# Two attention stages joined into one, first operands of a stage loaded under its predecessor, and the last head pair gated in quarters

### What does this kernel compute?

```
layer 0:  u = rms_norm(h);  cq, ckv, kr, g_a, q_b, k_b, v_b, g_b = split(u @ w_in)
          o_a = mla_attention(...)           # 8 heads, q and k of 96, v of 64, chunk-causal mask
          o_b = chunk_rel_attention(...)     # 8 heads of 64, band of 9 chunks of 64 keys, relative bias
          h += concat(o_a * silu(g_a), o_b * silu(g_b)) @ w_out
layer 1:  u = rms_norm(h);  q, k, v, g, f = split(u @ fox_w_in)
          o = softmax(q k^T / 8 + cum(log_sigmoid(f))_q - cum_k, causal) @ v     # 16 heads of 64
          h += (o * silu(g)) @ fox_w_out
after each layer:  h += (p[i] @ pe_w[i]) * sigmoid(rms_norm(h) @ pe_gate_w[i])
```

### What does the change do?

The MLA and chunked stages become one stage of 16 heads, with the mask, the bias and the row counts chosen by head. A buffer `area` is shared by the weight parts of projection stages and by q, k and the high part of the transposed probabilities of attention stages; `w_raw` is shared too. Near the end of a projection stage the q and k of the next stage's first head are loaded, and near the end of an attention stage the next stage's first weights. The last pair is gated for 256 queries at a time, inside the pipeline's loop. The first unit of a projection waits for its weights by quarters.

```diff
+    def load_qk(sync, kind, b, qs, ks, extra, come):
+        q, k, qx, kx = (qk_area[:, b, n, :] for n in range(4))
+        if kind == "mla":
+            pairs = [(q[0:QK], qs[0]), (k[0:QK], ks[0]), (qx[0:QK], qs[1]), (kx[0:QK], ks[1])]
...
+        for dst, src in pairs:
+            sync.dma_start(dst.bitcast(F32), src).then_inc(come, 16)
...
         def act_hi(self, act, c):
             for part, k in enumerate(self.parts(c)):
-                if c == 0:
+                if c == 0 and self.early:
+                    act.wait_ge(pre_w, self.early)
+                elif c == 0:
                     act.wait_ge(self.first[part], 16)
...
+                        if what == "e" and n == first_of[NCH - 1] + 1:
+                            sync.wait_ge(summed, wt.over_at[NCH - 2])
+                            sync.wait_ge(wt.lo_done, wt.count(NCH - 1))
+                            for i in range(4):
+                                sync.wait_ge(stored[i], 16 * sum(stores[i:outs_at["e", n]:4]))
+                            load_qk(sync, "mla", 0, s_mq[:, 0], s_mk[:, 0], None, pre_qk)
...
-    def stage_attention(kind, heads, first_pair, q_of, k_of, v_of, g_of, extra_of):
+    def stage_attention(tag, kinds, q_of, k_of, v_of, g_of, extra_of, pre_value, w_next):
...
                     for hd in range(heads):
-                        load_qk(hd)
-                        if chk:
+                        if hd > 0:
+                            wait(sync, scored, NT * (hd - 1))
+                            load_qk(sync, kinds[hd], hd % 2, q_of(hd), k_of(hd), extra_of(hd) if fox else None, in_qk[hd % 2])
+                        if kinds[hd] == "chk":
                             load_extra(hd)
                         load_v(hd)
                         if hd % 2 == 0:
                             load_gate(hd // 2)
+                    sync.dma_start(w_raw[:, 0:KD * 256].rearrange("q (k n) -> q k n", k=KD),
+                                   w_next[:, 0:256].rearrange("(k q) n -> q k n", q=P)).then_inc(pre_w, 16)
...
-                        if t == 0:
-                            pe.wait_ge(in_qk[b], 16 * QKDMA * (hd // 2 + 1))
-                            if fox and hd < 2:
+                        if s == 0:
+                            pe.wait_ge(pre_qk, pre_value)
+                            if fox:
                                 pe.wait_ge(ones, 1)
-                        wait(pe, maxed if chk else exped, s - 1)
+                        elif t == 0:
+                            pe.wait_ge(in_qk[b], qk_at[hd])
+                        if s >= 2:
+                            pe.wait_ge(maxed if is_chk[s - 2] else exped, s - 1)
...
+                    def gate_last(u):
+                        m, cols = NPAIR - 1, slice(2 * u * P, 2 * (u + 1) * P)
...
+                        nc.vector.tensor_tensor(gi[:, cols], gate[:, m % 2, cols], far[:, m % 2, u, 1, :], ALU.mult)\
+                            .then_inc(last_gi, 1)
+                        dve.wait_ge(last_gi, u + 1)
+                        dve.wait_ge(o_done, NU * (heads - 1) + u + 1)
+                        nc.vector.tensor_tensor(o[:, m % 2, cols], o[:, m % 2, cols], gi[:, cols], ALU.mult)\
+                            .then_inc(last_gated, 1)
+                    def give_last(u):
...
+                        dve.wait_ge(last_hi, u + 1)
+                        nc.vector.tensor_tensor(a_lo[:, m, cols], o[:, m % 2, cols], a_hi[:, m, cols].bitcast(F32), ALU.subtract)
...
+            wt = Weights(sp, (KD + KP) * 256, table, early=16 * (layer + 1))
...
-                    wt.load(sync, 0)
                     load_h(0)
...
+                        if more and what == "e" and n == first_of[NCH - 1] + 1:
...
+                            load_qk(sync, "fox", 0, f_q[:, 0], f_k[:, 0], s_cum[0], pre_qk)
...
                         for k in range(kt):
+                            if by_parts and k % 2 == 0:
+                                pe.wait_ge(wt.lo_done, k // 2 + 1)
...
-        stage_attention("mla", HEADS, 0, split_head(s_mq), split_head(s_mk), part(s_v), part(pairs_g), None)
-        stage_attention("chk", HEADS, HEADS // 2, split_head(s_q), split_head(s_k), part(s_v, HEADS),
-                        part(pairs_g, HEADS // 2), part(s_bias))
+        stage_attention("ab", ["mla"] * HEADS + ["chk"] * HEADS,
...
```

More of the change, by code:

```diff
@@ L117, in build, with __init__ @@
     CHK_Q, CHK_K, FOX_Q, FOX_K, MLA_Q, MLA_K = range(6)
-    class Weights:
[L122 to L126, removed]
+    area = G.sb("area", [P, 12 * S], F32R)
+    w_raw = G.sb("w_raw", [P, 3 * S])
+    pre_qk, pre_w = G.sem("pre_qk"), G.sem("pre_w")
+    qk_area = area[:, 0:8 * S].rearrange("r (b i n) -> r b i n", b=2, i=4)
+    QK_LOADS = {"mla": 4, "chk": 5, "fox": 7}
+    def load_qk(sync, kind, b, qs, ks, extra, come):
+        q, k, qx, kx = (qk_area[:, b, n, :] for n in range(4))
+        if kind == "mla":
+            pairs = [(q[0:QK], qs[0]), (k[0:QK], ks[0]), (qx[0:QK], qs[1]), (kx[0:QK], ks[1])]
+        else:
+            pairs = [(q[0:64], qs[0]), (k[0:64], ks[0]), (q[64:P], qs[0]), (k[64:P], ks[1]), (qx[0:64], qs[1])]
+        if kind == "fox":
+            pairs += [(kx[0:64], ks[0]), (kx[64:67], extra)]
+        for dst, src in pairs:
+            sync.dma_start(dst.bitcast(F32), src).then_inc(come, 16)
+    class Weights:
+        def __init__(self, sp, cap, table, early=0):
+            self.table, self.early = table, early
+            self.raw = w_raw[:, 0:cap]
+            self.hi = [area[:, n * cap:(n + 1) * cap] for n in (0, 2)]
+            self.lo = [area[:, n * cap:(n + 1) * cap] for n in (1, 3)]
             self.first = [sp.sem(f"w_first{n}") for n in range(4)]
@@ L178, in dve_lo @@
                 dve.wait_ge(self.hi_done, part + 1 if c == 0 else self.count(c))
-                nc.vector.tensor_tensor(self.view(self.lo[:, c % 2], c)[:, k, :], self.view(self.raw, c)[:, k, :],
-                                        self.view(self.hi[:, c % 2], c)[:, k, :].bitcast(F32), ALU.subtract)\
+                nc.vector.tensor_tensor(self.view(self.lo[c % 2], c)[:, k, :], self.view(self.raw, c)[:, k, :],
+                                        self.view(self.hi[c % 2], c)[:, k, :].bitcast(F32), ALU.subtract)\
                     .then_inc(self.lo_done, 1)
@@ L186, in halves @@
         def halves(self, c):
-            return self.view(self.hi[:, c % 2], c), self.view(self.lo[:, c % 2], c)
+            return self.view(self.hi[c % 2], c), self.view(self.lo[c % 2], c)
     def small_of_v(slot, small):
@@ L871, in stage_ab, with lowest, turned @@
             sp.end()
-    def stage_attention(kind, heads, first_pair, q_of, k_of, v_of, g_of, extra_of):
-        mla, chk, fox = (kind == k for k in ("mla", "chk", "fox"))
+    def stage_attention(tag, kinds, q_of, k_of, v_of, g_of, extra_of, pre_value, w_next):
         NT = ST
         NU = NT // 2
+        heads = len(kinds)
         NPAIR = heads // 2
         TILES = NT * heads
[L882 to L888, removed]
+        fox = kinds[0] == "fox"
+        is_chk = [kinds[s // NT] == "chk" for s in range(TILES)]
+        first_chk = kinds.index("chk") if "chk" in kinds else heads
+        def lowest(s):
+            return max(0, s % NT - BAND // P + 1) if is_chk[s] else 0
+        def turned(s):
+            js = list(range(lowest(s), s % NT + 1))
             cut = (len(js) + 1) // 2 if len(js) > 4 else 4
             return [js[n:n + cut] for n in range(0, len(js), cut)]
-        BEFORE = [sum(len(turned(t)) for t in range(n)) for n in range(NT + 1)]
+        BEFORE = [0]
+        for s in range(TILES):
+            BEFORE.append(BEFORE[-1] + len(turned(s)))
         def piece(s):
-            return BEFORE[NT] * (s // NT) + BEFORE[s % NT]
+            return BEFORE[s]
+        qk_at, counts = {}, [0, 0]
+        for hd in range(1, heads):
+            counts[hd % 2] += 16 * QK_LOADS[kinds[hd]]
+            qk_at[hd] = counts[hd % 2]
         def in_units(rows):
@@ L901, in stage_attention @@
         with ExitStack() as st:
[L902 to L910, removed]
+            sp = Space(st, tag)
+            q, k, qx, kx = (qk_area[:, :, n, :] for n in range(4))
+            far = sp.sb("far", [P, 2, NU, 2, 2 * P])
+            prob = sp.sb("prob", [P, 3, S])
+            extra = None if fox else sp.sb("extra", [P, 2, BAND])
             v = sp.sb("v", [P, 2, ST, P], F32R)
@@ L914, in stage_attention @@
             o = sp.sb("o", [P, 2, S])
[L915 to L918, removed]
+            pt_hi = area[:, 8 * S:12 * S].rearrange("q (u j n) -> q u j n", u=2, j=S // P)
+            pt_lo = sp.sb("pt_lo", [P, 2, S // P, 2 * P], F32R)
             neg_max = sp.sb("neg_max", [P, 4])
@@ L935, in stage_attention @@
             gated, out_hi, out_lo = sp.sem("gated"), sp.sem("out_hi"), sp.sem("out_lo")
-            ones, last_gated = sp.sem("ones"), sp.sem("last_gated")
-            QKDMA = 4 if mla else 7 if fox else 5
```

(95 more changed lines are left out.)

10 lines of the change are left out of this document (4 added, 6 removed).

### What did one profiled run look like?

One profiled execution on the slowest core, in us unless ns is written; L12 is line 12 of the kernel. 1 busy time (PEld: TensorE's weight loads), 2 busy tenths in 40 slices (PEclk: granted clock), 3 DMA queues, 4 the chain that ended last, 5 costly groups with the idle time before them and its releaser, 6 DMA issues. The chain is left out here.

```text
span 1994.9 us, 31875 instructions
## 1 busy us (share of the span) xinstructions
PE 1783.1 (89%) x12720; PEld 1637.5 (82%) x12720; DVE 955.8 (48%) x1797; ACT 827.3 (41%) x1702; POOL 98.3 (5%) x55
## 2 busy tenths in 40 slices
PE   5999778988996996999989999999968988869998
PEld 5999767867884775999988999998757777769898
DVE  5454556105774665234345444331057777722631
ACT  4433234215773675123153332312157878711410
POOL 0000000000210111000000000000002112100000
PEclk9999989998996998999999999999989999989999
DMA  5054468416424551510123433453174555251111
GB/s 179 22 197 143 119 160 220 122 56 171 127 75 111 138 129 42 184 54 27 49 106 106 127 123 119 131 138 102 45 178 122 142 138 129 64 180 48 64 64 38
DMA packets 178372, 223.94 MB, mean 112 GB/s; under 512 B 12857, under 2 KB 148297, under 8 KB 178225
## 3 DMA queue, kind: packets, MB, share of 16 engines
q1 hardware_dynamic: 177152, 218.43, 38.1%
q0 software_dynamic: 640, 2.62, 0.4%
q10 hardware_dynamic: 432, 0.85, 0.1%
HBM read 150.34 MB, written 77.29 MB: 114 GB/s over the span
## 5 line engine op out<-in xcount | busy, mean ns | idle before, releaser
L1562 PE MATMUL m_acc<-m_w_hi,g_a_hi 128*128 128x256 f32 (+1 forms) x1280 | 370.6, 290 | 19.0 <-DVE m_w_lo L179 14.6
L1562 PE MATMUL m_acc<-m_w_hi,g_a_lo 128*128 128x256 f32 (+1 forms) x1280 | 365.5, 286 | 0.0
L1562 PE MATMUL m_acc<-m_w_lo,g_a_hi 128*128 128x256 f32 (+1 forms) x1280 | 364.6, 285 | 0.0
L1562 PEld LDWEIGHTS m_acc<-m_w_hi,g_a_hi 128*128 128x128 f32 x1280 | 246.0, 192 | 19.4 <-DVE m_w_lo L179 14.7
L1562 PEld LDWEIGHTS m_acc<-m_w_lo,g_a_hi 128*128 128x128 f32 x1280 | 246.8, 193 | 0.0
L1562 PEld LDWEIGHTS m_acc<-m_w_hi,g_a_lo 128*128 128x128 f32 x1280 | 244.6, 191 | 0.0
L611 PE MATMUL pa_acc<-pa_w_hi,g_a_hi 128*128 128x256 f32 (+2 forms) x512 | 156.4, 305 | 15.9 <-DVE pa_w_lo L179 15.9
L1562 PE MATMUL t_acc<-t_w_hi,g_a_hi 128*128 128x256 f32 x512 | 146.9, 287 | 15.2 <-DVE t_w_lo L179 15.2
L611 PE MATMUL pa_acc<-pa_w_hi,g_a_lo 128*128 128x256 f32 (+2 forms) x512 | 151.8, 297 | 0.0
L611 PE MATMUL pa_acc<-pa_w_lo,g_a_hi 128*128 128x256 f32 (+2 forms) x512 | 151.5, 296 | 0.0
L1562 PE MATMUL t_acc<-t_w_hi,g_a_lo 128*128 128x256 f32 x512 | 145.6, 284 | 0.0
(11 more groups left out here) (284 smaller groups left out, 4136.4 us busy)
## 6 DMA issues: line engine op xcount, KB each, us to landing
m_w_raw<-in_fox_w_in SPq DMA_DIRECT2D x16, 1024.0 KB, 6.0
pa_w_raw<-in_ab_w_in SPq DMA_DIRECT2D x10, 1024.0 KB, 5.6
f_v<-m_pr SPq DMA_DIRECT2D x32, 256.0 KB, 2.8
fox_q<-f_q SPq DMA_DIRECT2D x32, 256.0 KB
fox_k<-f_k SPq DMA_DIRECT2D x32, 256.0 KB
fox_v<-f_v SPq DMA_DIRECT2D x16, 512.0 KB, 3.3
s_mq<-pa_xr SPq DMA_DIRECT2D x32, 192.0 KB, 3.0
s_mk<-pa_xr SPq DMA_DIRECT2D x32, 192.0 KB, 3.1
```

The lines of the kernel that those rows point to most:

```text
L1562: last = nc.tensor.matmul(dst, a[:, k, t * P:(t + 1) * P], w[:, k0 + k, 0:n], start=(k == 0 and a is m_hi and w is w_hi), stop=(k == kt - ...
```

### How long did it take before?

| | |
|---|---|
| time, median of 3 runs (lowest to highest) | 1992.19 us (1984.86 to 1993.88) |
| profiled execution, its time and its span | 1996.7 us, 1994.9 us |
| TensorE matmul busy | 1783.1 us, 89% |
| VectorE, ScalarE, GpSimd busy | 955.8, 827.3, 98.3 us |
| granted clock of TensorE, mean | 0.956 |
| granted clock, 609 to 624.5 us (border of `mla` and `chk`, TensorE idle) | 0.65 |
| granted clock, 624.5 to 640 us, and 640 to 680 us (start of `chk`) | 0.50, and 0.86 |
| granted clock, 596 to 603 us (end of `mla`) | 1.00 |
| first transfer issued in `fox`; memset of the ones in `fox_qx` | 1449.43 us; 1449.92 us, taking 1.76 us |
| two products and the high part of the last pair's gating in `chk` | 1.22, 1.22, 1.06 us |
| first transfer of weights issued in `m`, and in `t` | 792.61 us, 1756.32 us |

### What was predicted before the run?

Where the change acts only waiting bounds the kernel: TensorE stands still at five stage borders. Gains of 8.5 + 7.5 + 29 + 9 + 9.5 = 63.5 us take 1992 to 1929 us, range 1913 to 1946.

### What happened to the run time?

New time over old: 0.9715, so faster.

With the change the kernel takes 1935.64 us (median of 4 runs, 1934.11 to 1939.69); the kernel before, on the same chips, 1993.04 us (4 runs, 1984.86 to 2001.11). The ratio is 0.9715, with a 95% interval from 0.9673 to 0.9758: faster by 57.4 us.

The account below looks back on a forecast made before the run.

Parts of the forecast that it names:

- five borders between stages: Borders where TensorE stands still for 12 to 15 us each; gains there 8.5 + 7.5 + 29 + 9 + 9.5 us.
- The join: Border from MLA to chunked attention: without the barrier the first chunked pair costs 37.6 instead of 67 us, 29 us gained.
- The half clock: At the first chunked heads: clock granted at half from 624.5 to about 651 us, counted within the 29 us.
- First q and k: Starts of the MLA and forgetting stages: with q and k loaded before, first scores come 8.5 and 7.5 us sooner.
- The memset of 1.76 us: Start of the forgetting stage: a memset of 1.8 us, hidden so far, now comes first, leaving 7.5 us gained.
- The ends of attention: Borders into the two output projections: gating by quarters and weights already there save 9 and 9.5 us.
- 3 us from quarters: Into each output projection: gating quarters instead of whole tiles saves about 3 us.
- 6 to 6.5 us from weights already there: Into each output projection: the first matmul no longer waits for weights, 6 to 6.5 us saved.
- Early loads cost little: Early loads run under projection work, which leaves queues room, so they cost little; no size given.
- The strongest way to be slower: Chunked heads in the joined stream at half clock throughout: 84 us lost, 2012 us; slower was given chance 0.02.

### Why was the prediction right, and where its terms were not?

The forecast was a sum of waits at five borders between stages, 63.5 us and so 1929 us, range 1913 to 1946; the time is 1935.64 us, 57.4 us less than before by medians and 62.6 us less in the two profiled executions.

**The main cause** is that TensorE no longer stands still at borders: of the 62.6 us between the two profiled executions, 50.8 us are idle time of TensorE, and 11.8 us are shorter busy time for the same 12,720 matmuls. With MLA and chunked attention put back into two stages the kernel took 1962.2 us, so joining them is worth 26.6 us; with all early loads undone it took 1956.35 us, so these are worth 20.7 us. The rest of the 57.4 us is 10.1 us. By the traces TensorE's waiting by quarters for the first weights gives 3.6 and 3.0 us of it at the two output projections, and gating by quarters 1.7 and 1.2 us, together 9.5 us; no run undid the waiting by quarters alone.

**The join, forecast 29 us**, was read off as the time from the last MLA output to the first chunked pair, less a pair's period. The traces show 30.7 us, the run that undoes it 26.6. The forecast put 15.6 us of it down to idle TensorE and the rest to filling and half clock, and the traces split about so. From the last MLA scores to the last chunked output, for practically the same matmuls (939 recorded before, 941 after), the stretch fell from 187.5 to 156.3 us: 15.0 us less idle, and 16.2 us less busy at a clock of 1.00 instead of 0.87. Not all of the idle time is the wait for the load. With two stages, but chunked q and k loaded under MLA's last head, the kernel took 1951.73 us in one run: the load's wait is 10.5 us, and 16.1 us remain although the one gap in front of the first chunked score is only 3.75 us. In that trace 16.8 us lie between the last MLA scores and the first chunked one, in the joined stream 1.6 us; over the whole stretch it has 7.2 us more idle and 11.1 us more busy time than the joined stream, at 0.92 instead of 1.00. The gap shown at a border thus understates what the border costs: the pipeline empties with gaps of its own and fills again at a slow clock.

**The half clock** was rightly seen (0.50 from 624.5 to about 650.5 us before; 1.00 in every stretch from 605 to 740 us after). Its price no run isolates. From the first chunked score to the last row maximum it took 154.0 us before, 148.7 us with two stages and 17.6 us of half clock at the start, and 146.2 us joined; but the joined stream does MLA's last tiles in that time too (50 matmuls more up to the last output), so the 2.5 us between the last two are not the price. The trace before had more half-clock time than the trace with two stages (26 us, and three dips later), and why is open. A run that kept TensorE at work with transposes across the border was at half clock for 13.8 us of its first 53.0 us, where two stages alone had 21.2 us, and its first pair came 3.4 us sooner; later dips took that back. That is about 0.46 us for each us at half clock, an estimate from this one pair of traces, and by it the 21.2 us would cost some 10 us. Of this gate the Trainium skill, TensorE: Matmul & The Clock Gate, "Part 1: The HAM clock gate", says that it takes two values only, half and full, and none in between. The trace agrees: stretches are at 0.50 or 1.00, and the 0.66 of a 2 us stretch lies where the one passes into the other.

**First q and k, forecast 8.5 and 7.5 us**: 9.3 and 8.0 us in the traces, and 9.4 and 8.0 us come back when the early loads are undone. The memset of 1.76 us, hidden before, is now what the forgetting stage's first score waits for, as forecast (6.24 us idle are left there, of 14.26).

**The ends of attention, forecast 9 and 9.5 us** (3 us from quarters, 6 to 6.5 us from weights already there): from the last output to the first matmul 9.5 and 10.0 us in the traces, so the sum held, but by luck: both terms were mis-sized. Undoing the early load costs 2.7 and 3.0 us; 3.6 and 3.9 us come from TensorE starting on the first quarter of its weights, a line of the diff that the forecast did not price. The shares depend on which of the two is counted first: after the change the last quarter is split at 752.60 us and TensorE starts at 750.85 us, so with the weights already there quarters save only some 1.8 us and the load some 4.5 us. And gating by quarters does not give 3 us: it does shorten the tail by 3.1 us at the end of the forgetting stage (7.6 to 4.5 us from the last output to the first matmul), but gating inside the loop delays the last head by 1.5 and 1.9 us, because VectorE does it (0.88 us for the two products, 736.14 to 737.02 us) before the row maximum and the split that come next; net 1.7 and 1.2 us, and with whole-tile gating put back the kernel took 1935.66 us in one run, the same within scatter. This is the step of the forecast that failed.

**Early loads cost little**: shown as far as traces can. The projection stage between the attention stages takes 644.9 us before, from its first matmul to its last output, and 644.9 us again in a kernel that loads early; across all traces it lies between 644.9 and 646.8 us, with and without. The weights are loaded under the last attention heads, not under projections as the forecast had it, and those heads are no slower with the load (32.2 and 33.0 us) than without (32.2 and 33.2 us).

**The strongest way to be slower**, chunked heads at half clock throughout, did not come about: with no gap in front of them they ran at 1.00.

### What carries over to other kernels?

Price a border between two pipelined stages over the whole stretch from the last scores of one to the last output of the next, not by the gap shown in front of the next stage's first matmul: with the operands loaded ahead that gap was 3.75 us, while the stretch held 7.2 us more idle and 11.1 us more busy time than the joined stream. Loading ahead removed only the part that is a DMA wait (10.5 us); the other 16.1 us went when the stages ran as one stream. Where a first operand can be taken in parts, waiting part by part gave 3.6 us and 3.9 us with no load moved (0.9 us of the latter was lost again in front of the last part). Before work is put inside a pipelined loop to shorten its tail, see what stands behind it on that engine: 3.1 us saved in the tail cost 1.9 us in the loop.

### What did the hardware show that was not expected?

A clock kept full across a border did not stay full. With 60 transposes ahead of the chunked stage the granted clock was 1.00 through the idle 1.9 us and the first 2.4 us of scores, in which TensorE was shown busy for 2.40 us with 11 matmuls; then 0.66 for 2 us and 0.50 for 12 us, in which it was shown busy throughout, with 43 matmuls. In the joined stream the same heads began at 1.00, with MLA's last tiles between their scores: 40 matmuls in the first 5.4 us (591.64 to 597.00 us). So the chunked stage's opening, with no other stage's matmuls between its scores, fell to half clock here after an idle gap of 1.75 us as it did after one of 12.26 us, and a busy share of 100% did not show it. What made the clock fall no run tells.

Dips of the clock also come inside steady chunked work, 0.83 over 10 us at 680 and at 720 us in the kernel before, none in the kernel after; no run tells why.
